# Pass over u of a PEER layer: one-hots in two VectorE operations, pick in five steps, row dots placed by a budget, 24 fp32 tiles in place of 56

**Trace summary.** One profiled execution on the slowest core, in us unless ns is written; L12 is line 12 of the kernel. 1 busy time (PEld: TensorE's weight loads), 2 busy tenths in 40 slices (PEclk: granted clock), 3 DMA queues, 4 the chain that ended last, 5 costly groups with the idle time before them and its releaser, 6 DMA issues. The chain is left out here.

```text
span 1771.1 us, 25669 instructions
## 1 busy us (share of the span) xinstructions
PE 1683.0 (95%) x8969; PEld 1355.4 (77%) x8969; DVE 1295.6 (73%) x3305; ACT 635.1 (36%) x1006; POOL 335.6 (19%) x305
## 2 busy tenths in 40 slices
PE   7999898988999999999979999998999998999997
PEld 5877576777885556666979999997888887888885
DVE  2445666644558698796887777886888887888887
ACT  3333454533221112222434444664333333333333
POOL 0100011111001054434112221001322222222220
PEclk9997898989999999999989999999999999999999
DMA  6521000032316499989768886445999998999995
GB/s 228 192 98 48 2 1 1 1 110 96 95 48 214 139 322 367 321 305 332 242 210 273 273 281 210 132 128 203 332 320 322 317 327 310 311 319 322 319 325 207
DMA packets 198271, 380.78 MB, mean 215 GB/s; under 512 B 16243, under 2 KB 130739, under 8 KB 197532
## 3 DMA queue, kind: packets, MB, share of 16 engines
q1 hardware_dynamic: 158832, 226.39, 38.8%
q0 software_dynamic: 37952, 143.18, 23.0%
q10 hardware_dynamic: 1388, 9.98, 1.4%
HBM read 340.66 MB, written 41.98 MB: 216 GB/s over the span
## 5 line engine op out<-in xcount | busy, mean ns | idle before, releaser
L1894 PE MATMUL psum<-v_hi,wa_hi 128*128 128x512 f32 x768 | 301.7, 393 | 13.4 <-DVE wa_lo L1844 13.4
L1894 PE MATMUL psum<-v_lo,wa_hi 128*128 128x512 f32 x768 | 300.9, 392 | 0.0
L1894 PE MATMUL psum<-v_hi,wa_lo 128*128 128x512 f32 x768 | 300.8, 392 | 0.0
L1803 ACT ACTIVATE v_hi<-v_raw 128x1024 fp32r<-128x1024 f32 x126 | 133.7, 1061 | 330.5 <-PE psum L1894 262.3
L1430 POOL DMA_INDIRECT u_rows<-u,eid x128 | 167.9, 1312 | 368.4 <-DVE sdot L1569 325.4
L1783 POOL DMA_INDIRECT v_rows<-v,eid x128 | 132.3, 1034 | 534.4 <-DVE x_back L1855 377.5
L103 PE MATMUL psum<-h_hi,u_hi 128*128 128x384 f32 x576 | 200.2, 348 | 13.0 <-DVE u_lo L1578 13.0
L103 PE MATMUL psum<-h_hi,u_lo 128*128 128x384 f32 x576 | 195.5, 339 | 0.0
L103 PE MATMUL psum<-h_lo,u_hi 128*128 128x384 f32 x576 | 195.3, 339 | 0.0
L1840 DVE TENSOR_TENSOR v_lo<-v_raw,v_hi 128x1024 fp32r<-128x1024 f32 x126 | 154.4, 1225 | 43.8 <-ACT v_hi L1803 42.2
L1894 PEld LDWEIGHTS psum<-v_hi,wa_hi 128*128 128x128 f32 x768 | 145.6, 190 | 45.2 <-DVE wa_lo L1844 9.5
(11 more groups left out here) (296 smaller groups left out, 2843.2 us busy)
## 6 DMA issues: line engine op xcount, KB each, us to landing
v_raw<-v SPq DMA_DIRECT2D x126, 512.0 KB, 5.3
u_raw<-uT SPq DMA_DIRECT2D x66, 512.0 KB
v_first<-uT SPq DMA_DIRECT2D x62, 512.0 KB
acts<-act_out SPq DMA_DIRECT2D x128, 192.0 KB
acts_in<-acts SPq DMA_DIRECT2D x128, 192.0 KB
wq_raw<-wq SPq DMA_DIRECT2D x16, 512.0 KB, 3.6
gates<-dense ACTq DMA_DIRECT2D x4, 2048.0 KB, 12.2
gates<-gates SPq DMA_DIRECT2D x31, 256.0 KB
```

Of the source, the lines that this page charges most:

```text
L1803: act.activation(hi[:, c, :], raw[:, c, :], ACT.Copy).then_inc(vhi_ok, 1)
L1894: mm = pe.matmul(psum[:, 2 * t + b, :], w[:, c, ts], v[:, c, bs], start=(first and n == 0), stop=(last and n == 2), skip_group_check=True)
```

**Old kernel.**

- median of 3 runs: 1766.95 us (1765.1 to 1774.46)
- profiled execution, its own time: 1772.81 us
- its span, first to last instruction: 1771.1 us
- busy TensorE: 1683.0 us, 95%
- busy VectorE: 1295.6 us, 73%
- busy ScalarE: 635.1 us, 36%
- busy GpSimd: 335.6 us, 19%
- mean DMA rate: 215 GB/s
- granted clock of TensorE, mean: 0.97

**Reference program.**

```python
def peer_ffn(h, w_q, keys1, keys2, u, v):
    ...
    v1, i1 = lax.top_k(s1, K)
    v2, i2 = lax.top_k(s2, K)
    cand = (v1[..., :, None] + v2[..., None, :]).reshape(B, S, PEER_HEADS, K * K)
    cid = (i1[..., :, None] * PEER_NKEYS + i2[..., None, :]).reshape(B, S, PEER_HEADS, K * K)
    top, pos = lax.top_k(cand, K)
    eid = jnp.take_along_axis(cid, pos, axis=-1)
    gate = jax.nn.softmax(top, axis=-1).astype(h.dtype)
    ...
        act = jax.nn.gelu(jnp.einsum('cd,ced->ce', hx, u[e]), approximate=False)
        return jnp.einsum('ce,ced->cd', g * act, v[e])
```

**Modification.**

- A quad's five one-hot operations become two: one compares both keys (1024 elements, into `is12`), one multiplies the first half by all three gate pieces (1536 elements); `slot_key` and `slot_gate` are laid out by quad so that each is one operation. The product waits for the comparison straight ahead of it.
- `pick` is cut in five steps, each issued as one unit like a route step: the decoding, and for either key the selection (two operations) and the sum (four).
- `UNITS_AT` places routes and picks: those of the second chunk in tiles 17 to 44, of the third in tiles 47 to 77, where its five pick steps stand in 69 to 77.
- The row dots no longer follow `DOTS_AT`. `dots_at` goes through the tiles, adds up VectorE's other work and TensorE's time by the costs in `COST`, and places up to two dots in a tile while the work stays below a share of the time; the share is the lowest at which all 128 fit.
- `WHOLE` is 24: tiles 24 to 55 are split as well. `FIRST_QUAD` is 18.

The tables give these numbers for stretches of tiles (u_lo, quads, units of route and pick, dots):

| tiles | before | now |
|---|---|---|
| 15 to 23 | 0, 5, 5, 19 | 0, 4, 6, 16 |
| 24 to 35 | 0, 7, 7, 22 | 12, 8, 9, 16 |
| 36 to 46 | 0, 7, 7 and a pick, 19 | 11, 7, 1 and 5 of pick, 10 |
| 47 to 68 | 13, 13, 13, 24 | 22, 13, 16, 18 |
| 69 to 77 | 9, 6, a pick, 10 | 9, 6, 5 of pick, 7 |
| 78 to 107 | 30, 18, 0, 33 | 30, 18, 0, 57 |
| 108 to 127 | 20, 40, 0, 1 | 20, 40, 0, 4 |

```diff
-WHOLE = 56
+WHOLE = 24
...
-FIRST_QUAD = 17
+FIRST_QUAD = 18
...
-EARLY_DOTS = 6
-ROUTED_AT = (42, 67)
+LAST_DOT = 118
+PICK_STEPS = 5
+UNITS = PAIRS * ROUTE_STEPS + PICK_STEPS
...
-TURN_AT = tuple(quad_tile(ch * QUADS) - 1 for ch in range(CHUNKS))
-DOTS_AT = ((TURN_AT[0], EARLY_DOTS), (WHOLE, 78), (ROUTED_AT[1], 82), (DENSER, SLOTS))
...
+FIRST_AT = tuple(quad_tile(ch * QUADS) for ch in range(CHUNKS))
+TURN_AT = tuple(i - 2 for i in FIRST_AT)
+UNITS_AT = (((TURN_AT[0], 0), (44, UNITS)),
+            ((46, 0), (FIRST_AT[1] - 1, UNITS - PICK_STEPS), (FIRST_AT[1] + 9, UNITS)))
+COST = dict(whole=52, tile=42, gates=7, rest=12, hots=15, route=16, pick=23, slots=29, rows=25, dot=12.5)
...
+def dots_at():
+
+    def plan(share):
+        given, work, room, n = {}, 0, 0, 0
+        for i in range(TURN_AT[0] - 1, LAST_DOT + 1):
+            room += COST["whole" if i < WHOLE else "tile"] + COST["gates"] * len(quads_of(i))
+            work += COST["rest"] * (i >= WHOLE) + COST["hots"] * len(quads_of(i))
+            work += COST["slots"] * (i + 1 in FIRST_AT) + COST["rows"] * (i + 1 in TURN_AT)
+            work += sum(COST["route" if u < UNITS - PICK_STEPS else "pick"] for ch in range(2) for u in units_at(ch, i))
+            given[i] = 0
+            while i >= TURN_AT[0] and n < SLOTS and given[i] < 2 and work + COST["dot"] <= share * room:
+                work, n, given[i] = work + COST["dot"], n + 1, given[i] + 1
+        return n, given
...
-                dve.tensor_tensor(pairs(m.is1[:, q % 2]), iota, each(m.slot_key[:, 0]), ALU.is_equal
-                                  ).then_inc(is1_ok, 1)
-                dve.tensor_tensor(pairs(m.hot2[:, q % 2]), iota, each(m.slot_key[:, 1]), ALU.is_equal)
...
+                dve.tensor_tensor(m.is12[:, q % 2].rearrange("p c t (a b) -> p (c t) a b", b=2),
+                                  m.iota_pairs[:, :, :].unsqueeze(1).to_broadcast(wide), each(m.slot_key, wide),
+                                  ALU.is_equal).then_inc(is1_ok, 1)
                 dve.wait_ge(is1_ok, q + 1)
-                for g in range(3):
-                    ins = dve.tensor_tensor(pairs(m.hot1[:, q % 2, g]), pairs(m.is1[:, q % 2]), each(m.slot_gate[:, g]),
-                                            ALU.mult)
+                is1 = m.is12[:, q % 2, 0].rearrange("p t a -> p (t a)")
+                is1 = bass.AP(tensor=is1.tensor, offset=is1.offset, ap=[is1.ap[0], [0, 3], [1, QUAD * NKEYS]])
+                ins = dve.tensor_tensor(m.hot1[:, q % 2].rearrange("p g t (a b) -> p (g t) a b", b=2), is1,
+                                        each(m.slot_gate, deep), ALU.mult)
                 ins.then_inc(hot_ok, 1)
...
-                if i in TURN_AT:
-                    slots(TURN_AT.index(i))
+                if i + 1 in FIRST_AT:
+                    slots(FIRST_AT.index(i + 1))
                 for ch in range(2):
-                    while step[ch] < due(STEPS_AT[ch], i):
-                        route(dve, chain, m, ORDER[ch + 1], step[ch] // ROUTE_STEPS, step[ch] % ROUTE_STEPS)
-                        step[ch] += 1
-                        if ch == 0 and step[ch] == PAIRS * ROUTE_STEPS:
-                            pick(1)
-                if i == TURN_AT[1] + 1:
-                    pick(1)
-                while i >= TURN_AT[0] and s < due(DOTS_AT, i):
+                    for n in units_at(ch, i):
+                        unit(ch + 1, n)
+                for _ in range(DOTS.get(i, 0)):
                     dot(s)
                     s += 1
```

More of the change, by code:

```diff
@@ L1333, in due, with units_at @@
     return points[-1][1]
+def units_at(ch, i):
+    return range(due(UNITS_AT[ch], i - 1) if i >= TURN_AT[0] else 0, due(UNITS_AT[ch], i))
+def dots_at():
[10 more added lines that the diff above has]
+        return n, given
+    for share in range(70, 130):
+        n, given = plan(share / 100)
+        if n == SLOTS:
+            return given
+    assert False
+DOTS = dots_at()
 def gates_of(io, first, count):
@@ L1490, in _, with pick @@
             link = chain.link
-            def pick(part):
+            def pick(part, step):
                 cpos = m.cpos[:, :, :].rearrange("p h k -> p (h k)")
@@ L1503, in pick @@
[L1503 to L1508, removed]
@@ L1513, in pick @@
+                c, half = divmod(step - 1, 2)
+                if half == 0:
                     link(dve.tensor_tensor(m.pick[:, :, :, :],
@@ L1518, in pick, with unit @@
                                            m.wheref[:, c].unsqueeze(2).to_broadcast([P, SLOTS, TOPK // 2, 2]), ALU.mult))
[L1519 to L1525, removed]
+                    return
+                for n in (8, 4, 2):
+                    link(dve.tensor_tensor(whole[:, :, 0:n * TOPK], whole[:, :, 0:n * TOPK],
+                                           whole[:, :, n * TOPK:2 * n * TOPK], ALU.add))
+                link(dve.tensor_tensor(m.routed[:, c, cols].rearrange("p (h k) -> p h k", h=PH),
+                                       whole[:, :, 0:TOPK], whole[:, :, TOPK:2 * TOPK], ALU.add))
+                if c == 1:
+                    dve.tensor_tensor(m.routed[:, 2, cols].rearrange("p (h k) -> p h k", h=PH), m.ctop[:, :, :],
+                                      m.ctop[:, :, 0:1].to_broadcast([P, PH, TOPK]), ALU.subtract).then_inc(routed_ok, 1)
+            def unit(ch, n):
+                if n < PAIRS * ROUTE_STEPS:
+                    route(dve, chain, m, ORDER[ch], n // ROUTE_STEPS, n % ROUTE_STEPS)
+                else:
+                    pick(1, n - PAIRS * ROUTE_STEPS)
             def normalise(part, out):
@@ L1606, in _ @@
                     route(dve, chain, m, GT, pair, step)
-            pick(0)
+            for step in range(PICK_STEPS):
+                pick(0, step)
             link(dve.scalar_tensor_tensor(out=m.eid[:, :], in0=m.routed[:, 0, 0:SLOTS], scalar=float(NKEYS),
@@ L1610, in _ @@
             dve.tensor_copy(m.pause[:, :], m.ctop[:, 0, 0:1]).then_inc(eid_ok, 1)
-            for pair in range(PAIRS):
-                for step in range(ROUTE_STEPS):
-                    route(dve, chain, m, ORDER[0], pair, step)
-            pick(1)
+            for n in range(UNITS):
+                unit(0, n)
             dve.wait_ge(m.htok_ok, 1)
-            s, step = 0, [0, 0]
+            s = 0
             for i in range(TURN_AT[0] - 1, N_TILES):
@@ L1636, in _ @@
                     gate_rows(TURN_AT.index(i + 1))
-            assert s == SLOTS and step == [PAIRS * ROUTE_STEPS] * 2
+            assert s == SLOTS
             dve.wait_ge(sact_ok, 1)
```

53 lines of the change are left out of this document (28 added, 25 removed).

**Outcome.** Change in run time: -1.7%.

| | before | changed |
|---|---|---|
| median, us | 1770.7 (1765.1 to 1776.92, 4 runs) | 1740.11 (1737.22 to 1745.9, 4 runs) |
| ratio, 95% interval | | 0.9833 (0.9808 to 0.9859) |
| profiled execution, us | 1772.81 | 1739.11 |
| pass over u in it, us | 680.8 (535.6 to 1216.4) | 652.0 (531.4 to 1183.5) |
| TensorE's waits in the pass, us | 15.2 in 7 | 16.1 in 15 |

The change is faster by 30.6 us, 1.7%; the forecast was 36.2. In the profiled executions the pass over u is 28.8 us shorter, `combine` and what follows take 553.9 us where they took 554.7, and the stages ahead of the pass, which no edit touches, ended 4.2 us earlier in this execution.

What follows compares the result with a forecast made beforehand. TensorE was taken as the bound in the pass over u. Terms -31.4 - 15.8 - 2.0 + 6 + 3 + 4 = -36.2 us: 1736.6 us from the profiled 1772.81, 1731 us on the median's side; range 1717 to 1757 us.

Steps and rivals of the forecast that it cites:

- Term 1: 32 tiles split instead of fp32: 0.98 us less each on TensorE, -31.4 us; their u_lo and u_hi cost nothing.
- term 6: Tiles 78 to 107: gathers and u's loads ask 149 us of DMA in 138.5 (138 at the 1.32 rate); +4, bounds 0, +21.
- Term 2: Tiles 68 to 72: pick in five steps wins back the whole loss in waits and clock there, -15.8 us.
- Term 3: Start of the gates: first quad a tile later, fewer dots ahead; two waits of about 1 us go, -2.0 us.
- rival C: The fused one-hot product runs one element at a time, overloading VectorE: slower, +21 us, 1788 us; chance 0.07.
- Terms 4 and 5: VectorE over its room in tiles 24 to 35 makes TensorE wait, +6 us (2 to 8); lower clock, +3 (0 to 6).
- rival B: VectorE is 3% dearer than priced: term 4 becomes +13 and term 5 +6, 1741 us; chance 0.15.
- The rule I weighed: DMA engines alternate between queues packet by packet; by it alone term 6 would lie near its upper bound; not in the sum.
- Rival A: DMA binds late in the pass, tiles 78 to 107: term 6 at +21, 1749 us, or 1757 with clock; chance 0.15.
- The signs: No u_lo wait over 4 us, tiles 68 to 72 near 23 us, pass near 645, small waits in tiles 24 to 35.
- The sign for term 6: Term 6 is wrong if waits for u's loads or gathers appear in tiles 78 to 107 with DMA at full share.

Runs made afterwards that it cites:

- e11: The changed kernel with 56 fp32 tiles and the loads of u issued one tile earlier; 1755.03 us, ratio 0.9912 to the kernel before.
- e6: The changed kernel with each load of u issued one tile earlier; 1726.66 us, ratio 0.9756 to the kernel before.
- e1: The changed kernel with 56 fp32 tiles again (WHOLE = 56), the row dots placed anew by the budget; 1757.7 us, ratio 0.9923 to the kernel before.
- e2: The kernel before with only the third chunk's pick cut in five steps, at tiles 69 to 77; 1759.98 us, ratio 0.9939.
- e7: The changed kernel with row dots placed by a limit on VectorE's lag and loads of u one tile earlier; 1723.96 us, ratio 0.9745 to the kernel before.
- e13: The changed kernel with loads of u issued one tile earlier from tile 78 on only; 1742.64 us, ratio 0.9853 to the kernel before.
- e9: The changed kernel with each row gather after the first seven fetching half a row; 1736.11 us, ratio 0.9814 to the kernel before.
- e10: The kernel before with only the loads of u issued one tile earlier; 1766.67 us, ratio 0.9987.

**Why the prediction was right, and where it was not.**

**Term 1** (-31.4) is right as work: with the loads in time it measured 28.6 (e11 against e6), and of the 2.8 short most is TensorE's waits, 2.1 us more in e6 than in e11. Its "nothing" for the 32 u_hi was wrong: ScalarE had the time for them, but they ask for u earlier (term 6). In the changed kernel itself only 16.6 arrived (e1), since the late loads of term 6 came with the splitting.

**Term 2** (-15.8): the stretch went from 38.9 to 24.0 us, 14.9 off; 23.1, the sum I had worked out, stands in e11. The edit alone gives 11.4 (e2); the rest, with the wait of 1.87, went only with the new order.

**Term 3** (-2.0) is right: both waits of about 1 us at the first quads are gone. **The one-hots** ran at 0.687 and 0.958 us, as priced, and rival C fell with that. From VectorE by form, the whole execution:

```profile
L1643 DVE TENSOR_TENSOR hot<-is,slot_gate 128x1536 bf16<-128x1536 bf16 x96 | 92.0, 958 | 3.3
...
L1637 DVE TENSOR_TENSOR is<-iota_pairs,slot_key 128x1024 bf16<-128x1024 bf16 x96 | 65.9, 687 | 15.9 <-PE psum L1713 15.8
```

By the Trainium skill's "VectorE: DVE Perf Modes", section "What auto-detection actually checks", the product keeps its rate; the row agrees.

**Terms 4 and 5** (+6, +3) had the place right, tiles 24 to 35, and were somewhat high: taking the overload away gave 5.3 us, waits and clock together (e6 against e7, 3.5 of it waits). By the number alone rival B, a dearer VectorE at 1741 us, fits the measured 1740 better than my forecast; but it needed 13 and 6, and VectorE's prices were as set, the one-hots above and a u_lo at 1222 ns where it was 1223.

**Term 6** (+4) is the step that failed. Late loads cost 13.0 us (e6), within its bounds of 0 and +21, but for another reason and in another place; that the bounds held was luck. The gates' times place it: measured from the pass's start, the changed kernel is behind e6 by nothing at tile 27, 3.1 us at tile 37, 10.8 at tile 61, 11.7 at tile 75 and 13.1 at the end. In tiles 78 to 107, where I had put the whole term, 1.4 us came, with the DMA engines at a share of 1.00; e13 shows it from the other side. Two things were missing in my working.

- *I compared sums of DMA time over thirty tiles with the time there was. What decides is one load: its time to landing against its lead.* A load of tile i + 3 is issued once the activations of tile i - 1 are there and their store is issued. An fp32 tile needs it when TensorE reaches the tile, three tiles of 5.14 us and more later, over 15 us. A split tile needs it a tile sooner, for u_hi runs as soon as tile i + 1 is done, and the tiles are 4.16 us: some 8 to 10 us, an estimate from these prices. So term 1 itself moved the deadline. In e1_whole56, whose tiles 24 to 55 are fp32, loads were just as slow and delayed nobody, 665 to 845 us, v_first and then u_raw:

```profile
DMA to landing us min/median/max: 5.8/7.1/13.3
...
DMA to landing us min/median/max: 3.8/6.6/9.2
```

- *I left out the gates' stores.* They leave in four transfers of 2 MB by ScalarE's queue, in the changed kernel at 697.29, 760.61, 818.94 and 884.84 us. Beside them the slowest loads took 11.5, 10.3, 12.7 and 9.9 us to land, all four into `v_first`; the median of that buffer's loads from 640 to 935 us is 5.5. TensorE's waits between tiles 29 and 75 follow the stores, some 12 to 28 us behind each: 715.49 and 721.46, 782.72 and 788.69, 833.38 and 840.39, 896.52. After that none is longer than 0.9 us. The DMA queues of 818 to 842 us (packets, MB, share of 16 engines):

```profile
q1 hardware_dynamic: 2944, 2.88, 36.7%
q0 software_dynamic: 702, 2.55, 29.7%
q10 hardware_dynamic: 144, 2.10, 20.6%
```

In 960 to 1080 us no such store runs; loads of u landed there in 7.5 and 6.9 us (medians of v_first and u_raw), at most 9.8. u_hi waited for 21 of these 26, but soon enough to be made up for: TensorE hardly noticed. e9, which leaves these stores alone, keeps the waits behind the second, third and fourth. That the stores are what pushes a load over its lead was read from the traces, and no kernel without them, or with them in pieces, was run. Nor was one in which all loads go to buffers laid out like `u_raw`, though the slowest go to `v_first`, where a load writes pieces of 128 columns.

*The rule I weighed.* The packet-by-packet turns of the Trainium skill's "DMA: Bandwidth & Descriptors", section "Queues, rings and completion order", spoke against this change, and a third busy queue beside the loads fits it: 5.5 us to landing without one, 12.7 with one. It says nothing of the deadline, which is where the error was.

**The sum.** Forecast for the pass: 680.8 - 36.2 = 644.6, measured 652.0, 7.4 more. Term 6 was 9.0 short (13.0 for 4). Without terms 4 to 6 the forecast is 631.6, and e6, with its loads in time, took 639.0: all the rest, terms 4 and 5 and what terms 1 to 3 fell short, came to 7.4 where I had 9, so 1.6 was given back. 5.3 of the 7.4 is what another placement of the dots takes away. The forecast was right in its direction, and 1740 lies inside the range, but the middle was 9 us low. That the profiled execution, 1739.11 us, came within 2.5 of the 1736.6 forecast for it is luck: 5.0 came from stages that no edit touches, and the start of the pass lies anywhere from 526.2 to 535.6 us in the profiled executions of this study. Rival A had the right resource, the DMA, with the wrong stretch and cause. Its sum was off by two: term 6 at +21 makes -19.2 and not -17, so 1748 us, and 1756 with the clock. In term 6 itself the 138 holds with that window's own price of u, 2.10 us a tile; at the 2.17 of the text it is 140.

**The signs.** No wait over 4 us came (the longest is 3.04), pick's stretch and the one-hots came as said, and the pass did not (652.0 for 645). The small waits were to cluster in tiles 24 to 35: 8.9 of 16.1 us lie there, and 2.7 of these, at tiles 34 and 35, went with e6 and so were late loads. The sign for term 6 looked at tiles 78 to 107, where loads were late by ScalarE's waits and cost next to nothing. VectorE shows no wait for a gather. The last stage came out 0.8 us shorter; I had called any move there a sign of error, which asked more than two executions can tell.

**What to carry to other kernels.**

When an edit adds a step between a transfer and its user (here the split), it moves the transfer's deadline: compare the lead from issue with the longest time to landing in the trace, transfer by transfer, and add every large store on another queue; the mean DMA share says neither. If TensorE's waits name an engine, look at what that engine waited for before giving it less work: here the other placement of the dots was worth nothing until the loads were issued a tile earlier, and then 5 us of pass. A wait of the engine between, ScalarE here, is no price either: 25 of 38 cost next to nothing. The price is read on the engine that bounds. And a load that stands behind a store in a queue waits for that store's engine, even with its own buffer free; issuing it a tile earlier cost nothing in the kernel that did not need it (e10).

**What the runs showed of the hardware.**

- Two 512 KB loads took 12.5 and 12.7 us to land while a 2 MB store and gathers were under way, where their neighbours took 5.3 and 5.5.
- The DMA engines were not at their limit where late loads cost time: in 757 to 907 us the changed kernel had a share of 0.83 and 278 GB/s, with TensorE busy 144.8 of 150 us; with the loads a tile earlier it was 0.87 and 293 GB/s, and TensorE was busy all 150.
- TensorE's clock was granted at 0.91 in a window of 20 us that held a wait of about 3 us, so a part of it, seemingly, at the lower of the two levels; the same window without the wait was at 1.00. Over the pass, 8.6 us of waits taken away (e6) gave back 13.0, some 0.5 us more for each microsecond of waiting, put down to the clock.
- With 2 KB of each 4 KB row gathered (e9), ScalarE's waits for loads of u fell from 124.4 to 22.8 us.
